# VectorE takes the mixer's work in an order of its own, and the final norm is split into a scaling by feature and one by token

**Trace summary.** One profiled execution on the slowest core, in us unless ns is written; L12 is line 12 of the kernel. 1 busy time (PEld: TensorE's weight loads), 2 busy tenths in 40 slices (PEclk: granted clock), 3 DMA queues, 4 the chain that ended last, 5 costly groups with the idle time before them and its releaser, 6 DMA issues.

```text
span 1505.4 us, 18206 instructions
## 1 busy us (share of the span) xinstructions
PE 1467.4 (97%) x6631; PEld 1186.8 (79%) x6631; DVE 791.0 (53%) x1022; ACT 554.6 (37%) x707; POOL 25.2 (2%) x48
## 2 busy tenths in 40 slices
PE   7999999999999999999999888999989999999997
PEld 6888888888888888888888756666778888888886
DVE  6645543664555454454455535454456653564564
ACT  6443322323234323233144424334535543552342
POOL 1000000000000000000000000000000000000000
PEclk9999999999999999999999899999999999999999
DMA  6324455245323333433322211110131322332221
GB/s 202 110 87 138 161 181 176 84 133 189 126 90 106 112 126 126 153 126 110 127 95 83 75 56 57 56 57 28 56 110 57 111 85 83 111 103 92 87 81 56
DMA packets 135789, 158.18 MB, mean 105 GB/s; under 512 B 2513, under 2 KB 129071, under 8 KB 135743
## 3 DMA queue, kind: packets, MB, share of 16 engines
q1 hardware_dynamic: 129024, 131.08, 27.0%
q0 software_dynamic: 6240, 26.30, 5.2%
q10 hardware_dynamic: 479, 0.17, 0.0%
HBM read 155.44 MB, written 2.10 MB: 105 GB/s over the span
## 4 chain that ended last, share of the span: by engine, by line
PE 91%; DVE 4%; ACT 3%; issue 1%; DMA 0%; DVEq 0%; ACTq 0%
PE bank L445 28%; PE bank L447 28%; PE bank L446 28%; DVE weights_lo L1160 1%; ACT weights_hi L801 1%; PE aux L467 1%; PE aux L757 1%; PE aux L480 1%; PE aux L733 1%; PE bank L733 1%; PE aux L668 0%; PE bank L743 0%; PE aux L743 0%; PE aux L506 0%; PE bank L725 0%
## 5 line engine op out<-in xcount | busy, mean ns | idle before, releaser
L445 PE MATMUL bank<-operand_hi,weights_hi 128*128 128x512 f32 x1936 | 764.9, 395 | 6.0 <-DVE operand_lo L1172 5.6
L447 PE MATMUL bank<-operand_hi,weights_lo 128*128 128x512 f32 x1936 | 755.4, 390 | 0.0
L446 PE MATMUL bank<-operand_lo,weights_hi 128*128 128x512 f32 x1936 | 755.4, 390 | 0.0
L445 PEld LDWEIGHTS bank<-operand_hi,weights_hi 128*128 128x128 f32 x1936 | 364.7, 188 | 90.7 <-issue 15.0
L447 PEld LDWEIGHTS bank<-operand_hi,weights_lo 128*128 128x128 f32 x1936 | 364.6, 188 | 77.1
L446 PEld LDWEIGHTS bank<-operand_lo,weights_hi 128*128 128x128 f32 x1936 | 365.0, 189 | 74.7 <-issue 1.2
L1160 DVE TENSOR_TENSOR weights_lo<-raw,weights_hi 128x1024 fp32r<-128x1024 f32 (+1 forms) x244 | 296.2, 1214 | 166.1 <-ACT weights_hi L801 160.2
L801 ACT ACTIVATE weights_hi<-raw 128x1024 fp32r<-128x1024 f32 (+1 forms) x244 | 253.5, 1044 | 300.1 <-PE bank L447 300.1
L806 ACT ACTIVATE operand_hi<-value 128x512 f32 (+1 forms) x80 | 50.6, 633 | 119.6 <-DVE value L1384 34.0
L1170 DVE TENSOR_TENSOR operand_lo<-value,operand_hi 128x512 fp32r<-128x512 f32 (+1 forms) x80 | 55.1, 689 | 40.9 <-ACT operand_hi L806 40.9
L1627 DVE SCALAR_TENSOR_TENSOR conv_or_gate<-bank,vector_table,conv_or_gate 128x511 f32<-128x511 f32 x44 | 32.9, 747 | 80.4 <-ACT conv_or_gate L1117 78.6
(11 more groups left out here) (223 smaller groups left out, 712.9 us busy)
## 6 DMA issues: line engine op xcount, KB each, us to landing
raw<-in_w_in SPq DMA_DIRECT2D x40, 1024.0 KB, 5.2
raw<-in_w_ff SPq DMA_DIRECT2D x32, 1024.0 KB, 5.4
ada_or_attention<-in_w_ada POOLq DMA_DIRECT2D x16, 1536.0 KB, 7.6
raw<-in_w_up SPq DMA_DIRECT2D x22, 1024.0 KB, 5.1
raw<-in_w_out SPq DMA_DIRECT2D x8, 1024.0 KB, 5.0
raw<-in_w_down SPq DMA_DIRECT2D x8, 1024.0 KB, 4.9
raw<-in_w_proj_a SPq DMA_DIRECT2D x4, 1024.0 KB, 7.3
raw<-in_w_proj_b SPq DMA_DIRECT2D x4, 1024.0 KB, 6.4
```

Of the source, the lines that this page charges most:

```text
L445: pe.matmul(dst[:, :], wh, ah, start=(kt == 0), stop=False)
L446: pe.matmul(dst[:, :], wh, al, start=False, stop=False)
L447: mm = pe.matmul(dst[:, :], wl, ah, start=False, stop=(kt == k_tiles - 1))
```

**Timings so far.**

- time, median of 3 (range): 1508.59 us (1508.02 to 1509.91)
- profiled execution: its time, its span: 1507.14 us, 1505.4 us
- mean granted TensorE clock in it: 0.987 of full speed
- TensorE matmul, weight load: 1467.4 us (97%), 1186.8 us (79%)
- VectorE, ScalarE, GpSimd: 791.0 us (53%), 554.6 us (37%), 25.2 us (2%)
- chain that ended last, by engine: PE 91%, DVE 4%, ACT 3%, issue 1%
- DMA read and written: 155.44 MB and 2.10 MB, mean 105 GB/s

**Computes.**

```
def first_block(x, ...):                      # sizes: s = 512, D = 1024
    proj = rmsnorm(x, norm_mix_g) @ w_in      # 1024 x 7168, cut into u, v, bg, cg, xs, ga, gb
    a = gelu(u) * spatial_gating(rmsnorm(gelu(v), norm_v_g))
    c = bg * causal_dwconv(cg * xs, conv_w)
    x = x + (sigmoid(ga) * (a @ w_proj_a) + sigmoid(gb) * (c @ w_proj_b)) @ w_out
    x = x + relu(rmsnorm(x, norm_ff_g) @ w_ff1) ** 2 @ w_ff2
    return rmsnorm(x, norm_final_g)
def second_block(x, c, ...):
    mod = silu(c) @ w_ada + b_ada             # shift1, scale1, gate1, shift2, scale2, gate2
    h = rms_norm(x, g_norm1) * (1 + scale1) + shift1
    q, k, v, gq, gk, gv, gg, gf = split(h @ w_in)
    o_sb = stick_breaking_attention(q, k, v)  # 8 heads of 64
    log_alpha = log_sigmoid(gf @ w_fg2 + b_fg2) / 16
    o_gla = gla_chunk_causal(gq, gk, gv, log_alpha)   # 4 heads, chunks of 64 tokens
    o_gla = rms_by_head(o_gla) * g_gla_out * silu(gg)
    x = x + (1 + gate1) * (concat(o_sb, o_gla) @ w_out)
    h2 = rms_norm(x, g_norm2) * (1 + scale2) + shift2
    val, gte = split(causal_depthwise_conv(h2 @ w_up))
    x = x + (1 + gate2) * ((val * silu(gte)) @ w_down)
    return rms_norm(x, g_final)               # the final norm
```

**Change tried.** VectorE gets an order of its own, VECTOR_MIXER: the work that a finished tile brings (weights_lo, and what hangs on "tile") is held back until the next tile or part, and turns, z and the first half of the gates go ahead of it. The second half of a gate (sum, scan, decay) is an event "decayed" of its own on VectorE and ScalarE. In all orders the mixer's other events stand ahead of "sp". The final norm multiplies by the gain by feature, turns the tiles inside the last down projection, and multiplies the turned rows by 1/rms by token, half on ScalarE and half on VectorE, with one store for each 128 tokens. At the start the first two weight tiles are rounded between x's tiles, ScalarE's Gelu table is loaded earlier, and the root and silu of small vectors go from there into the phase u.

```diff
-    order += [("tile", 4), ("turn_v", 3), ("fg", 0), ("tile", 5), ("fg", 1), ("tile", 6), ("fg", 2), ("tile", 7)]
+    order += [("tile", 4), ("turn_v", 3), ("fg", 0), ("tile", 5), ("fg", 1), ("tile", 6), ("fg", 2), ("decayed", 0),
+              ("tile", 7)]
...
         for part in range(PARTS):
             order.append(("part", (t, part * KT // PARTS, (part + 1) * KT // PARTS)))
+            order += others.get((t, part), [])
             if shaped:
                 order.append(("sp", shaped.pop()))
-            order += others.get((t, part), [])
...
                     shaped.append(step)
+                if step == 0:
+                    order.append(("decayed", 1))
                 if 1 <= step <= N_ITEMS:
                     order.append(("tri", step - 1))
                 if step >= 2:
...
+def vector_order():
+    def ends_tile(event):
+        return event[0] == "tile" or (event[0] == "part" and event[1][2] == KT)
+    order, held, late = [], None, []
+    for event in MIXER:
+        if event[0] in ("tile", "part"):
+            if held is not None:
+                order += [held] + late
+            held, late = None, []
+            if ends_tile(event):
+                held = event
+        elif held is None or event[0] in ("turn_v", "turn_k", "turn_gv", "z") or event in (("fg", 1), ("fg", 2)):
+            order.append(event)
+        else:
+            late.append(event)
+    return order + ([held] if held is not None else []) + late
...
             gv = gates[:, :].rearrange("p (b n) -> p b n", b=NBLK)
-            for half in range(2):
-                sp.wait_ge(out_kept, 4 * (half + 1))
-                sp.dma_start(ov[:, :, half * S:(half + 1) * S], gv[:, :, half * S:(half + 1) * S])\
-                  .then_inc(out_written, 16)
-            sp.wait_ge(out_written, 32)
+            for b in (0, 2, 1, 3):
+                sp.wait_ge(act_scaled if b < 2 else dve_scaled, b % 2 + 1)
+                sp.dma_start(ov[:, b, :], gv[:, b, :]).then_inc(out_written, 16)
+            sp.wait_ge(out_written, 4 * 16)
...
                     stream_quad(F["mlp"] + 6 * c + 4 + i, 0, made(MADE["mlp"] + KT * c))
             quads("last_up", 1, MADE["n4"], 3)
-            with pe.Fori(0, 2) as i:
-                stream_quad(F["last_down"] + i, 0, made(MADE["last"]), LAST_K)
-            sum_squares("final")
-            spread_rms("final")
-            for n in range(KT):
+            def turn_out(n):
                 pe.wait_ge(value, VALUED["final"] + n + 1)
                 if n >= 2:
                     pe.wait_ge(out_kept, n - 1)
                 turn(aux[2 + n % 2], tA[n % 2], out_turned)
+            for i in range(2):
+                q = F["last_down"] + i
+                stream(q, (0, 1), 0, made(MADE["last"]), LAST_K)
+                if i == 1:
+                    turn_out(3)
+                for k in (2, 3):
+                    stream(q, (k,), 0, None, LAST_K)
+                    for n in ((4 * i, 4 * i + 1) if k == 2 else (4 * i + 2,)):
+                        turn_out(n)
+            sum_squares("final")
+            turn_out(7)
...
-            for d in range(4):
+            for d in range(2):
                 scale_x(d)
             for k in range(2):
                 weights(0, k)
-            for d in range(4, KT):
+            for d in range(2, KT):
                 scale_x(d)
...
             act.activation(rms[:, 0:NBLK], stat[:, 0:NBLK], ACT.Sqrt, bias=epsc[:, :], scale=1.0 / D).then_inc(rms_done, 1)
+            act.preload_act_table(ACT.Gelu)
             for k in (2, 3):
                 weights(0, k)
...
             keep_rms("n1")
-            act.wait_ge(table_kept, 2)
-            act.activation(gain2[:, :], col(C_NFIN, KT), ACT.Square).then_inc(gain2_done, 1)
-            act.wait_ge(gain2_done, 1)
-            act.activation(gain2[:, :], gain2[:, :], ACT.Sqrt, bias=epsc[:, :]).then_inc(gain2_done, 1)
-            act.activation(cvec[:, :], col(C_C, KT), ACT.Silu).then_inc(c_ready, 1)
...
                     act.activation(stat[:, NBLK:2 * NBLK], stat[:, 0:NBLK], ACT.Sqrt, bias=epsc[:, :],
-                                   scale=1.0 / D).then_inc(v_rms, 1)
+                                       scale=1.0 / D).then_inc(v_rms, 1)
+                    act.wait_ge(table_kept, 2)
+                    act.activation(gain2[:, :], col(C_NFIN, KT), ACT.Square).then_inc(gain2_done, 1)
+                    act.wait_ge(gain2_done, 1)
+                    act.activation(gain2[:, :], gain2[:, :], ACT.Sqrt, bias=epsc[:, :]).then_inc(gain2_done, 1)
+                    act.activation(cvec[:, :], col(C_C, KT), ACT.Silu).then_inc(c_ready, 1)
...
                     act.activation(gate_e[p], gate_e[p], ACT.Ln, bias=one).then_inc(g_log, 1)
+                elif kind == "decayed":
+                    p = n
                     act.wait_ge(g_rest, p + 1)
...
+            out_rows = gates[:, :].rearrange("p (b n) -> p b n", b=NBLK)
+            def keep_out(n):
+                act.wait_ge(out_turned, n + 1)
+                act.activation(out_rows[:, :, n * P:(n + 1) * P],
+                               aux[2 + n % 2][:, :].rearrange("p (b n) -> p b n", b=NBLK), ACT.Copy).then_inc(out_kept, 1)
             for i in range(2):
                 for k in range(4):
-                    square_x("final")(4 * i + k, F["last_down"] + i, k)
+                    n = 4 * i + k
+                    square_x("final")(n, F["last_down"] + i, k)
                     if i == 0:
                         weights(F["last_down"] + 1, k, LAST_K)
+                    if n >= 2:
+                        keep_out(n - 2)
+            keep_out(6)
             norm("final", None, preload=False)
-            for n in range(KT):
-                act.wait_ge(out_turned, n + 1)
-                act.activation(gates[:, :].rearrange("p (b n) -> p b n", b=NBLK)[:, :, n * P:(n + 1) * P],
-                               aux[2 + n % 2][:, :].rearrange("p (b n) -> p b n", b=NBLK), ACT.Copy).then_inc(out_kept, 1)
+            keep_out(7)
+            act.wait_ge(inv_done, NORM["final"] + 1)
+            act.wait_ge(out_kept, KT)
+            for b in range(2):
+                act.activation(out_rows[:, b, :], out_rows[:, b, :], ACT.Copy,
+                               scale=rms[:, NBLK + b:NBLK + b + 1]).then_inc(act_scaled, 1)
...
-            for d in range(4):
+            for d in range(3):
                 keep_x(d)
                 if d >= 1:
                     split_scaled_x(d - 1)
-            split_scaled_x(3)
             for k in range(2):
                 weights(0, k)
-            for d in range(4, KT):
+            for d in range(3, KT):
                 keep_x(d)
-                if d >= 5:
-                    split_scaled_x(d - 1)
+                split_scaled_x(d - 1)
             split_scaled_x(7)
...
+            def sum_gate(p):
+                y, e = gate_y[p], gate_e[p]
                 dve.wait_ge(g_log, p + 1)
                 dve.scalar_tensor_tensor(out=y, in0=y, scalar=0.0, in1=e, op0=ALU.max, op1=ALU.add).then_inc(g_sp, 1)
                 dve.wait_ge(g_sp, p + 1)
                                   ev[:, :, CHUNK - 1:CHUNK].to_broadcast([P, NCH, CHUNK]), ev,
                                   ALU.subtract).then_inc(g_rest, 1)
...
-            for event in MIXER:
+            for event in VECTOR_MIXER:
...
                     softplus_gate(n - 1, event)
+                elif kind == "decayed":
+                    sum_gate(n)
...
                 for k in range(4):
                     q = F["last_down"] + i
                     dve.wait_ge(tile_done, 4 * q + k + 1)
-                    grow_scaled(3)(4 * i + k, q, k)
-                    all_but_last_square("final")(4 * i + k, q, k)
+                    n = 4 * i + k
+                    grow_scaled(3)(n, q, k)
+                    if n >= 2:
+                        dve.wait_ge(out_turned, n - 1)
+                    dve.wait_ge(bank_read[k], q + 1)
+                    dve.tensor_scalar(tA[k % 2][:, :], tile(x, n), col(C_GFIN + n), None, ALU.mult).then_inc(value, 1)
                     if i == 0:
                         weights(q + 1, k, LAST_K)
-            norm("final", None, lambda n: col(C_GFIN + n))
+                    all_but_last_square("final")(n, q, k)
+            dve.wait_ge(rms_done, NORM["final"] + 1)
+            dve.reciprocal(rms[:, NBLK:2 * NBLK], rms[:, 0:NBLK]).then_inc(inv_done, 1)
+            dve.wait_ge(inv_done, NORM["final"] + 1)
+            dve.wait_ge(out_kept, KT)
+            out_rows = gates[:, :].rearrange("p (b n) -> p b n", b=NBLK)
+            for b in (2, 3):
+                dve.tensor_scalar(out_rows[:, b, :], out_rows[:, b, :], rms[:, NBLK + b:NBLK + b + 1], None,
+                                  ALU.mult).then_inc(dve_scaled, 1)
```

More of the change, by code:

```diff
@@ L122 @@
 MIXER = mixer_schedule()
+def vector_order():
[14 more added lines that the diff above has]
+    return order + ([held] if held is not None else []) + late
```

(2 more changed lines are left out.)

**Effect.** Change in run time: -1.2%.

The kernel after the change takes 1491.07 us (1490.94 to 1491.40, four runs), beside 1508.72 us (1508.02 to 1509.91) for the kernel before on the same chip: a ratio of 0.9883, with a 95% interval of 0.9865 to 0.9900, thus 17.6 us less. The span of the profiled execution fell from 1505.4 to 1489.2 us, 16.2 us. The profiled execution of the kernel before took 1507.14 us, less than any of its four timed ones, so the traces account for 16.2 of the 17.6 us.

What follows compares the result with a forecast made beforehand. TensorE, busy 97% of the span, was taken as the bound. Mixer -13 us, end -1.6 us net, start about nothing and phase u hidden summed to about -14.5 us: 1494 us, between 1489 and 1500.

Steps and rivals of the forecast that it cites:

- the two long waits: Mixer: TensorE's waits for VectorE's order, 5.0 us at the low-rank product and 4.1 us at the first triangle product.
- the end: Last growth of x to span's end, 17.0 us: 4.6 us saved, six turns cost about 3 us, net -1.6 us.
- the smaller waits: Mixer: TensorE's smaller waits for turned copies, claimed to give about 1 us.
- the start: Kernel start: worth about nothing; first matmul waits for x's last tiles as well, and the Gelu load delays weights.
- the second long wait: Mixer, first triangle product: 4.1 us for sp; nearly all goes with z first and the gate's second half behind it.
- The low-rank product's wait: Mixer: 5.0 us for a turned tile's copy; turn first takes 4.2 us, plus 2.5 us of slow matmuls.
- The first triangle product's wait: Mixer: 4.1 us for sp; z ahead of the gate's second half takes nearly all, plus about 1.2 us slow matmuls.
- The forecast's sum for the stores: At the end: 2 MB flows from about 1494.9 at some 385 GB/s and ends near 1500.8.
- Phase u: First block's product for u: claimed to hide its 2 us of added work.
- The way to the other side: Held weights_lo too late for later tiles, inserted turns stall TensorE at its lower clock: 1512 us; slower had chance 0.03.

**Why the prediction was right, and where it was not.**

The forecast was 1494 us, between 1489 and 1500; the kernel took 1491.07 us, 17.6 us less than before instead of 14.5. The gains at the two long waits and at the end came out near the forecast; the smaller waits, the start and half of the reason for the second long wait did not. The misses cancel in part: the smaller waits, with the clock behind them, gave 1.9 us more than forecast, and the start took 1.2 us.

The main cause is VectorE's own order in the mixer: put into the kernel before alone, it took 1491.10 us, a ratio of 0.9886 (0.9870 to 0.9903), against 0.9883 for the whole change. VectorE works its list in order, so what stands behind a waiting weights_lo waits too, even if its own data is there. In the kernel before, the second gate's product ran from 896.96 to 898.08 us, and VectorE took it up at 903.37, behind a weights_lo that had waited 2.2 us for ScalarE and ran from 902.23. The Trainium skill, in "PSUM — Partial Sum Buffer", section "Engine vs sequencer instructions", says that the queues of ScalarE, VectorE and GpSimd are strict FIFO. The trace agrees: VectorE kept to its list there.

- The low-rank product's wait: 4.2 us forecast to go, and 2.5 us of slow matmuls behind it. The wait fell from 5.0 to 0.8 us, and its 24 matmuls took 5.6 us (871.38 to 876.94) instead of 8.2. Right, in mechanism and size. With VectorE put back into the common order and all else kept, the wait of 5.0 us came back and the kernel took 1499.83 us.
- The first triangle product's wait: 4.1 us and 1.2 us of slow matmuls forecast, by taking z first and the gate's second half behind it. From the copy of the tile ahead of the gates to the first weight tile behind that product, the kernel before takes 29.7 us (890.35 to 920.08) and the kernel after 23.8 (882.62 to 906.44): 5.9 us. The size was right, the reason half right. With the gate in one piece and VectorE in its own order the kernel took 1491.30 us, no more than after. With VectorE in the common order and the gate cut the wait stayed away too; with both undone the wait of 4.1 us was back, at 1505.43 us. Either edit is enough. Nor is z taken ahead of the weights: it starts right behind a weights_lo that had waited 2.2 us, before as after. What came forward is the second gate: counted from that copy, VectorE takes it up after 7.8 us instead of 13.0, and z follows after 16.3 us instead of 22.0.
- The term that was mis-sized is the smaller waits for turned copies, forecast at 1 us. The mixer won 15.6 us; less 6.8 us around the low-rank product (19.2 to 12.4 us from the copy of one tile to that of the next) and 5.9 us around the triangle product, 2.9 us are left: 1.4 us ahead of the first q tile and 1.8 us behind the last, less 0.3 us lost in between. The small waits themselves gave some 0.8 us: waits of 0.9, 0.4 and 1.6 us for VectorE went, and others of 1.1 and 1.0 us came. What the forecast left out is TensorE's clock away from the two long waits. Behind the last q tile the idle time fell by 0.6 us and the busy time of as many matmuls by 1.2 us, at a mean granted clock of 1.00 instead of 0.98; in the kernel before, matmuls shortly behind the 1.6 us wait ran at a granted 0.50 (1050 to 1052 us). The kernel with common order and uncut gate, where the moved events alone took this wait away, bears it out: its mixer is 1.6 us shorter, all of it in that stretch, at a granted 1.00. Ahead of the first q tile, 0.9 us are the wait, and 0.5 us lie at the norm, at a clock of 0.71 instead of 0.65, which no run explains.
- The end: 4.6 us forecast to be saved and 3 us of turns to be paid. Between the traces 5.1 us were saved and the turns cost 3.3 us, net 1.8 beside a forecast of 1.6. The forecast's sum for the stores is off by 0.5 us: 2.10 MB at its 385 GB/s from 1494.9 us on end at 1500.3, not 1500.8. With the old end put back, the kernel took 3.0 us more than one with the new end on that chip (with the gate in one piece, which alone costs nothing); in its trace the old end took 19.1 us at a granted clock of 0.64, in that of the kernel before 17.0 us at 0.84.
- The start: forecast at nothing. It lost 1.2 us up to the first norm in the trace; with the old start put back the kernel took 1490.28 us, about 1 us less than with the new one, in runs that overlap. The delay of the weights by the early Gelu load had been seen (the load runs from 25.1 to 26.4 us, two weight tiles right behind it), but not its consequence: vector_table is copied behind those weights, and TensorE waits 1.3 us for it, while the Gelu wait that goes is 0.7 us.
- Phase u (the first block's product for u, which now holds the root and silu of the small vectors) hides its added 2 us: right. TensorE is busy without a gap around it (56.20 of 56.20 us from 37.2 to 93.4, as from 36.0 to 92.2 before), and the shift is +1.2 us behind it (92.2 to 93.4) and still +1.2 us at the norm ahead of the feed-forward.

The parts do not simply add up. The order alone won 16.9 us, and start, end and moved events without order and gate won 2.5 us, but the whole change won 17.6 us. One reason shows in the traces. From the last q tile to the first growth of x it is 104.7 us before, 103.0 us with the events moved ahead of sp but the order common, 101.7 us with VectorE's order alone, and 102.9 us with both. Either takes the wait of 1.6 us away, so it is won once, and the moved events bring a wait of 1.0 us that the order alone does not have.

The way to the other side, held weights_lo that come too late and turns at the lower clock, did not show: no wait of TensorE for weights_lo stands in the list of the kernel after, and its granted clock was 1.00 from 1212 to 1477 us, over the turns.

The clock made a good part of the win: in the mixer 6.9 of the 15.6 us are TensorE's busy time, for as many matmuls. Behind the 5.0 us wait TensorE was granted 0.50 of its clock, 1.2 GHz, and after the change, with 0.8 us of wait, 1.00. The Trainium skill, in "TensorE: Matmul & The Clock Gate", section "Part 1: The HAM clock gate (the "warmup" mystery)", puts it so: "the default state is throttled, and activity releases the throttle." The trace agrees: of that product's 24 matmuls, which run without a gap behind the wait, the first 13 lasted 0.61 to 0.63 us and the last ten 0.39 to 0.40.

**What to carry to other kernels.**

When several engines walk one list of events, the order that suits TensorE need not suit the helper: on the helper, put first what TensorE waits for next (copies that free a buffer, the opening of a long chain), and behind it the work that is needed only four tiles later and itself waits for another engine. Price such a wait with the matmuls behind it: here 13 of the 24 ran at half clock and added 2.6 us to 5.0 us. Before one of two edits is credited with a win, undo each alone and both together: here undoing the gate's cut cost nothing, undoing the order some 8.5 us, and undoing both some 14 us.

**What the runs showed of the hardware.**

The same old end, instruction for instruction, took 17.0, 17.7 and 19.1 us in three kernels, at a mean granted clock of 0.84, 0.72 and 0.64. In the 18 us ahead of it TensorE was busy throughout at a granted 1.00 in all three, so what made its clock differ is not shown. The kernel before spread over 1506.0 to 1509.9 us in 24 runs, the kernel after over 1490.9 to 1491.4 in four. A difference of 1 to 2 us between two kernels with that end is therefore not the edit's price by itself.
